# A preamble and an attention stage in another order: modulation units, squares, bias products; turns ahead of values

## The edit

In the preamble ScalarE copies the first modulation unit before it squares x, not after; TensorE computes the bias products right after the columns of unit 0, and VectorE copies them out after the first addition; the root of the norm comes after unit 2, not after unit 1. In the attention TensorE computes the turned probabilities of unit u before the values of unit u - 1; the turned compressed probabilities go to columns 128 to 384 of the PSUM tile `pc`, which holds the compressed scores, instead of `po`, which holds the outputs; the waits follow (the turn of an even unit waits for the compressed maxima of unit u + 2, the values of an even unit wait for the output copy), and ScalarE copies the output of unit u - 1 after the turned probabilities of unit u.

```diff
--- before.py
+++ after.py
@@ -596,12 +596,13 @@
                         for q in range(2):
                             wt.split_lo(dve, wt.at(q), DC)
                     ada_add(dve, ada, pt[1][:, 0, :], early, n)
-                    if n == 1:
-                        root_vector(dve, root, pr, rt5, rs)
+                    if n == 0:
                         dve.wait_ge(bi_done, 1)
                         dve.tensor_copy(bias_old[:, :, :], pb[:, 0:2, :])
                         dve.tensor_copy(bias_cmp[:, :], pb[:, 2, 0:NCMP])
                         dve.tensor_copy(strided(bias_new[:, :, :], [1, 2 * NSMP]), pb[:, 3, 0:2 * NSMP])
+                    if n == 2:
+                        root_vector(dve, root, pr, rt5, rs)
 
             @block.scalar
             def _(act):
@@ -623,14 +624,15 @@
                 act.wait_ge(lb_done, 3)
                 act.activation(strided(sm[:, 3:5, :], [1, 8]), strided(sm[:, 1:3, :], [1, 8]), ACT.Exp).then_inc(lbe_done, 1)
                 act.wait_ge(ev_done, len(jobs))
-                for c in range(DC):
-                    square(act, root, x, c, sq)
                 for n in range(len(early)):
                     if n == 3:
                         for q in range(2):
                             wt.split_hi(act, wt.at(q), DC)
                     ada_copy(act, ada, pt[0][:, 0, :], md, n)
-                    if n == 1:
+                    if n == 0:
+                        for c in range(DC):
+                            square(act, root, x, c, sq)
+                    if n == 2:
                         root_scalar(act, root, pr, rt5, rs, eps, idle)
 
             @block.tensor
@@ -663,13 +665,15 @@
                     mm.then_inc(tr_done, 1)
                 wt.credit_tensor(pe)
 
-                def unit(n):
+                def turned(n):
+                    if n >= 1:
+                        pe.wait_ge(ada.add_done, n)
+                    ada_turn(pe, ada, pt[1][:, 0, :], md, n)
+
+                def columns(n):
                     if n >= 1:
                         pe.wait_ge(ada.md_done, n)
                     ada_columns(pe, ada, pt[0][:, 0, :], ada_raw, n)
-                    if n >= 1:
-                        pe.wait_ge(ada.add_done, n)
-                    ada_turn(pe, ada, pt[1][:, 0, :], md, n)
 
                 pe.wait_ge(la_done, 1)
                 for h in range(2):
@@ -677,17 +681,21 @@
                 mm.then_inc(rev_done, 1)
                 pe.wait_ge(ev_done, len(jobs))
                 pe.wait_ge(sel_done, 4)
-                unit(0)
-                unit(1)
-                pe.wait_ge(rev_ev, 2)
-                root_tensor(pe, root, ssq, pr, rt5, mean, ident)
+                columns(0)
                 pe.wait_ge(la_done, 5)
                 for m in range(2):
                     pe.matmul(pb[:, m, :], spread[:, 0, :], old[:, m, :], start=True, stop=True)
                 pe.matmul(pb[:, 2, 0:NCMP], spread[:, 0, :], cmpc[:, :], start=True, stop=True)
                 pe.matmul(pb[:, 3, 0:2 * NSMP], spread[:, 1, :], newc[:, :], start=True, stop=True).then_inc(bi_done, 1)
-                unit(2)
-                unit(3)
+                turned(0)
+                columns(1)
+                turned(1)
+                columns(2)
+                turned(2)
+                pe.wait_ge(rev_ev, 2)
+                root_tensor(pe, root, ssq, pr, rt5, mean, ident)
+                columns(3)
+                turned(3)
 
         def norm_buffers(at):
             return sb("tmp", [P, 3, T], at=at), sb("ts", [P, DC, NSMP], at=at)
@@ -1311,6 +1319,8 @@
                         cmp = lambda g: pe.matmul(pc[:, 0, 32 * g:32 * g + nc_], q[g], kct[rows[g], NB * NCMP:NB * NCMP + nc_],
                                                   start=True, stop=True)
                         if not recent:
+                            if u >= 4:
+                                pe.wait_ge(pt_dve, u // 2 - 1)
                             cmp(0).then_inc(first_cmp, 1)
                         for g in range(GROUPS):
                             mm = pe.matmul(pss[g][:, 0, 0:w], q[g], pj[rows[g], KV0 + (4 if recent else 2), 0:w], start=True, stop=True)
@@ -1330,10 +1340,11 @@
                                 mm = pe.transpose(pts[g][:, 0, t * P:(t + 1) * P], sc[:, u % 4, g * SEQ + t * P:g * SEQ + (t + 1) * P], ident[:, :])
                         if not recent:
                             if u >= 2:
-                                pe.wait_ge(o_done, u // 2)
                                 pe.wait_ge(pt_dve, u // 2)
+                            if u + 2 < NU:
+                                pe.wait_ge(max_done, parts(u + 2) + 2)
                             for g in range(GROUPS):
-                                mm = pe.transpose(po[0:nc_, 0, (g + 1) * P:(g + 2) * P], sc[:, u % 4, 2 * SEQ + 32 * g:2 * SEQ + 32 * g + nc_], ident[:, :])
+                                mm = pe.transpose(pc[0:nc_, 0, (g + 1) * P:(g + 2) * P], sc[:, u % 4, 2 * SEQ + 32 * g:2 * SEQ + 32 * g + nc_], ident[:, :])
                         mm.then_inc(t_done, 1)
 
                     def values(u):
@@ -1342,6 +1353,8 @@
                         pe.wait_ge(pt_dve, u // 2 + 1)
                         out = [po[g * DH:(g + 1) * DH, 0, 0:P] for g in range(GROUPS)]
                         if not recent:
+                            if u >= 2:
+                                pe.wait_ge(o_done, u // 2)
                             for g in range(GROUPS):
                                 pe.matmul(out[g], vcn[0:nc_, NB, g * DH:(g + 1) * DH], pT[0:nc_, u % 2, 2 * SEQ + g * P:2 * SEQ + (g + 1) * P],
                                           start=True, stop=False)
@@ -1371,9 +1384,9 @@
                         if u + 2 < NU:
                             scores(u + 2)
                         half_tile(u)
+                        turn(u)
                         if u >= 1:
                             values(u - 1)
-                        turn(u)
                     values(NU - 1)
 
                 @block.vector
@@ -1417,7 +1430,7 @@
                         dve.wait_ge(t_done, u + 1)
                         if u >= 2:
                             dve.wait_ge(pv_done, 2 * u - 2)
-                        dve.tensor_copy(pT[0:nc_, u % 2, 2 * SEQ:], po[0:nc_, 0, P:3 * P]).then_inc(pt_dve, 1)
+                        dve.tensor_copy(pT[0:nc_, u % 2, 2 * SEQ:], pc[0:nc_, 0, P:3 * P]).then_inc(pt_dve, 1)
 
                     def evacuate(i):
                         wt.multiplied(dve, wt.at(i))
@@ -1467,12 +1480,12 @@
                     for u in range(NU):
                         if u + 1 < NU:
                             exps(u + 1)
-                        if u >= 1:
-                            outputs(u - 1)
                         i, second = divmod(u, 2)
                         if second and i + 2 < NT + len(follow):
                             wt.split_hi(act, wt.at(i + 2), DC)
                         copy_turned(u)
+                        if u >= 1:
+                            outputs(u - 1)
                     outputs(NU - 1)
 
                 wt.base += NT
```

## The program it belongs to

```
mods = (silu(c) @ ada_w[l] + ada_b[l])            # shift, scale, gate from the conditioning c
n = modulate(rmsnorm(x, norm_g[l, 0]), shift[:, 0], scale[:, 0])
x = x + 0.5 * gate[:, 0] * swiglu(n, ffn_w_in[l, 0], ffn_w_out[l, 0])
n = modulate(rmsnorm(x, norm_g[l, 1]), shift[:, 1], scale[:, 1])
qa, kva, ga, qb, fb, ib, gb, ma, mb = split(n @ w_in[l])
o_cmp = softmax(q @ k_cmp * s + bias_c) @ v_cmp   # keys compressed 32 to 1
o_sel = softmax(q @ k_sel * s + bias_s) @ v_sel
o_win = softmax(q @ k_win * s + bias_w) @ v_win
o_a = g0 * o_cmp + g1 * o_sel + g2 * o_win
... # HGRN2 mixer, merge, second SwiGLU; after the layers a last RMSNorm
```

## Where the time went without the edit

| what | us |
|---|---|
| time, median of 3 (lowest, highest) | 3229.75 (3225.5, 3232.1) |
| the profiled execution, its own time | 3228.39 |
| its span | 3226.6 |
| busy: TensorE matmul, weight load | 2988.8, 2845.1 |
| busy: VectorE, ScalarE, GpSimd | 1342.8, 967.0, 55.4 |

### Profiler output for the unedited kernel

The page is one execution under the profiler, slowest core; times in us unless marked ns, Lnnn a source line. Parts: engine busy times, 40 slices in busy tenths (PEclk is TensorE's granted clock), DMA queues, the critical chain, the costliest instruction groups (busy, mean ns, idle before and its releaser), DMA issues. The chain is left out here.

```text
span 3226.6 us, 58691 instructions
## 1 busy us (share of the span) xinstructions
PE 2988.8 (93%) x24863; PEld 2845.1 (88%) x24863; DVE 1342.8 (42%) x2775; ACT 967.0 (30%) x1593; POOL 55.4 (2%) x32
## 2 busy tenths in 40 slices
PE   6999997899789899999989999888995998899998
PEld 5999997778579899999989999887873998899997
DVE  4232334355363453333342333543653635433334
ACT  3222222344242332222232222332443313322222
POOL 0000000000030000000000000000001200000000
PEclk8999998999889899999999999999997989899999
DMA  7745225432352436232256422273216325223232
GB/s 266 233 136 179 86 86 151 115 100 60 98 145 71 132 92 229 80 91 86 82 178 205 158 85 86 82 182 108 79 34 175 92 66 159 66 87 91 86 92 68
DMA packets 525543, 378.80 MB, mean 117 GB/s; under 512 B 43780, under 2 KB 470682, under 8 KB 524004
## 3 DMA queue, kind: packets, MB, share of 16 engines
q1 hardware_dynamic: 494346, 307.24, 33.3%
q10 hardware_dynamic: 30938, 67.85, 5.8%
HBM read 344.25 MB, written 39.07 MB: 119 GB/s over the span
## 5 line engine op out<-in xcount | busy, mean ns | idle before, releaser
L202 DVE TENSOR_TENSOR w_lo<-w_raw,w_hi 128x1024 fp32r<-128x1024 f32 (+1 forms) x390 | 483.3, 1239 | 1102.9 <-ACT w_hi L197 1102.8
L197 ACT ACTIVATE w_hi<-w_raw 128x1024 fp32r<-128x1024 f32 (+1 forms) x390 | 405.7, 1041 | 1320.5 <-PE pa L214 680.2
L214 PE MATMUL pa<-nhi,w_hi 128*128 128x272 f32 x1408 | 296.8, 292 | 27.8 <-DVE nlo L257 26.0
L214 PE MATMUL pa<-nhi,w_lo 128*128 128x272 f32 x1408 | 293.0, 290 | 0.0
L214 PE MATMUL pg<-nhi,w_lo 128*128 128x272 f32 x1408 | 292.8, 290 | 0.0
L214 PE MATMUL pg<-nhi,w_hi 128*128 128x272 f32 x1408 | 292.7, 289 | 0.0
L214 PE MATMUL pa<-ghi,w_hi 128*128 128x272 f32 x1408 | 291.5, 288 | 1.3 <-DVE glo L816 1.3
L214 PE MATMUL pa<-nlo,w_hi 128*128 128x272 f32 x1408 | 292.2, 289 | 0.0
L214 PE MATMUL pg<-nlo,w_hi 128*128 128x272 f32 x1408 | 291.9, 289 | 0.0
L214 PE MATMUL pa<-ghi,w_lo 128*128 128x272 f32 x1408 | 291.4, 288 | 0.0
L214 PE MATMUL pa<-glo,w_hi 128*128 128x272 f32 x1408 | 290.2, 288 | 0.0
(11 more groups left out here) (350 smaller groups left out, 4564.4 us busy)
## 6 DMA issues: line engine op xcount, KB each, us to landing
w_raw<-in_ffn_w_in SPq DMA_DIRECT2D x352, 192.0 KB, 2.8
ada_raw<-in_ada_w ACTq DMA_DIRECT2D x26, 2048.0 KB, 9.8
w_raw<-in_w_in SPq DMA_DIRECT2D x156, 192.0 KB, 2.9
w_raw<-in_ffn_w_out SPq DMA_DIRECT2D x128, 192.0 KB, 2.7
w_raw<-in_ffn_w_in SPq DMA_DIRECT2D x176, 128.0 KB, 2.9
ada_raw<-in_ada_w SPq DMA_DIRECT2D x10, 2048.0 KB, 11.7
w_raw<-in_ffn_w_out SPq DMA_DIRECT2D x160, 128.0 KB, 2.4
w_raw<-in_w_in SPq DMA_DIRECT2D x94, 128.0 KB, 3.1
```

Source lines behind the costliest of these rows:

```text
L197: act.activation(self.hi[slot][:, 0:k, :], self.raw[slot][:, 0:k, :], ACT.Copy).then_inc(self.hi_done, 1)
L202: dve.tensor_tensor(self.lo[slot][:, 0:k, :], self.raw[slot][:, 0:k, :], self.hi[slot][:, 0:k, :].bitcast(F32), ALU.subtract).then_inc(sel ...
L214: mm = pe.matmul(out[:, half, 0:HALF], w[slot][:, k0 + n, :], x[:, n, half * HALF:(half + 1) * HALF], start=(n == 0 and w is self.hi and x ...
```

## On the chip

Change in run time: -0.47%.

| what | before | after |
|---|---|---|
| time, median (lowest, highest), 4 runs each, us | 3227.62 (3224.58, 3232.1) | 3212.04 (3210.43, 3220.12) |
| the profiled execution, its own time, us | 3228.39 | 3220.12 |
| its span, us | 3226.6 | 3218.3 |
| TensorE matmul busy, us | 2988.8 | 2985.2 |
| mean granted TensorE clock | 0.952 | 0.950 |

The ratio of after to before is 0.9953, with a 95% interval of 0.9933 to 0.9973: 15.6 us faster by the medians, 8.7 to 21.6 us by the interval. The profiled execution of after is the longest of its four.

What follows compares the result with a forecast made beforehand. The prediction took a TensorE, ScalarE and VectorE chain to bound the preamble and a nearly full TensorE the attention. Near 4.8 us from the preamble and near zero, at best 1 us, from attention made 5.5 us: 3224.2 us, range 3219 to 3229.

Steps and rivals of the forecast that it cites:

- TensorE is occupied almost without a gap, so a new order can only take away the short waits that are left.: Attention stages: TensorE taken as full, so reordering saves only short waits; sum near zero, at best 1 us.
- The output wait: Attention: turned compressed probabilities waited for the output copy, 0.2 us late, about six times in both layers, 1.2 us saved.
- The price at the head of the stage: Attention: values of unit 1 now come after the 1.90 us wait for the weighing, costing 0.4 us in each layer.
- The new wait for the compressed maxima: Attention: a wait added by the change, which may add 0.2 us where unit 1's values move behind the weighing.
- The preamble, 4.8 us.: Preamble: bias products and unit 1's columns fill TensorE's idle time; 3.5 + 3.6 - 1.6 - 0.7, near 4.8 us.
- The sum.: Whole kernel: 5.5 us less, 3224.2 us, from near 4.8 us in the preamble and near zero in attention.
- no change by over 0.2% as the likeliest case: Whole kernel: chance 0.59 of within 0.2%, 0.36 of faster by more, 0.05 of slower.
- The stated way to a slower kernel: Unit 3's weights arrive late and each attention unit loses 0.1 us to new waits, 64 times: 3231 us.

Runs made afterwards that it cites:

- The two comparisons: The changed kernel against the kernel before, timed twice: 3212.04 against 3227.62 us (ratio 0.9953), and once more 3214.92 against 3228.3 us (0.996).

## Review

### Why the prediction was wrong

**The main cause of the measured gain, which the prediction did not have.** The kernel became 15.6 us faster (3227.62 to 3212.04 us, ratio 0.9953, interval 0.9933 to 0.9973), and the larger part lies in the attention, for a reason that is not a wait. TensorE's work there has three shapes: weights of 128 x 128 (projection, turns), of 128 x 64 (values) and of 64 x 128 (scores). Before, the order in an iteration was scores, projection, values, turns: four changes of shape. After, it is scores, projection, turns, values: three, as projection and turns share the full shape. (The compressed values, 7 to 31 rows by 64 columns, add a change of their own ahead of the other values, in every second iteration and in both orders.) The compressed turns, 128 x 7 to 128 x 31, count with the full shape: between them and the other turns nothing was lost. The change that fell away had cost 0.085 us between the projection and what follows (3.194 against 3.109 us) and 0.055 to 0.06 us in the first turns behind the values, 0.145 us in each of 62 iterations, 9.0 us. With the attention part alone the kernel was 8.1 us faster (0.9973, 0.996 to 0.9986); with the values put ahead of the turns again and all else as changed, the kernel was 7.7 us slower than the changed one, and both extra times were back.

That it is the shape, and not the order, the waits or the PSUM tile, is shown by three kernels. With the values made products of 128 columns, which adds both groups of heads into one block but keeps the order of before and all waits, the projection took 3.10 us again wherever the first product of the values had 128 rows too, and the eight turns took 0.87 us; where that first product had only 7 to 31 rows, the projection kept its 3.19 to 3.205 us. And with the turns moved inside the projection the time stayed at that of the changed kernel (0.9966, 0.9951 to 0.9981), while with the values moved inside it, a fourth change of shape, the kernel lost 10.1 us. The Trainium skill, page TensorEngine Tiling (Array Packing), section Key Properties, says that going over to another tiling mode, and not merely to another tile of the same mode, drains TensorE. The traces agree in that every such step took extra time: 0.085 to 0.10 us ahead of the first product of the new shape and 0.05 to 0.12 us more behind it. The records of the weight loads show part of the reason, first in the kernel before, then in the changed one:

```profile
733.23 0.31 PEld L1351 LDWEIGHTS po<-pT,kvn 128*64 128x64 f32 x6
```

```profile
730.40 0.37 PEld L1340 LDWEIGHTS t<-ident,sc 128*128 128x128 f32 x3
```

The last product of the half tile starts at 733.02 and at 730.39 us. Where the shape stays, the next weights are loaded from 0.01 us after that start, under the running product; where it changes, from 0.21 us after it. Whether the load waits because the array is emptied first, the runs do not show.

**"TensorE is occupied almost without a gap, so a new order can only take away the short waits that are left."** This is the step that failed: it put the cost of the order itself at nothing, and that cost was 9.0 us. The profile calls TensorE busy for 99.90 of 100 us there, but the busy time is laid over modelled ends of matmuls, and a stop of 0.09 us between two starts is inside it. The same 100 us held 829 matmuls before and 850 after, both at a clock of 1.00, and the busy time of the weight loads rose from 82.91 to 86.11 us. The starts in the timeline showed it before the change: the step from the last pair of projection matmuls to the values was 0.34 us, those within the projection 0.25 us.

**The output wait, 0.2 us in about six units, 1.2 us.** Right. Two turns ahead of the compressed block took 0.472 us before; with the order of before but the compressed block moved to the tile `pc` they took 0.274 us.

**The price at the head of the stage, 0.4 us or a little more in each layer.** Right in the first layer. The values of unit 1 ran ahead of the wait for the weighing before, and behind it after; the iteration with this wait took 9.49 us before (655.21 to 664.70) and 9.90 us after (654.16 to 664.06), with the clock at 0.50 behind the wait in both. In the second layer it took 8.27 us before, at a clock of 1.00, and 9.78 us after, where the clock stood at 0.50; a second trace of the changed kernel, at 1.00, has 6.50 us there. So the clock moved this place by more than the order did. The wait of TensorE there was 1.90 us before and 2.95 us after in the first layer; that the longer wait makes the low clock more likely is not shown. The new wait for the compressed maxima, put at 0.2 us, cost nothing that could be seen: no piece of the later iterations is longer in the changed kernel than in the others.

**The preamble, 4.8 us.** The mechanism was right: the bias products and the columns of the second unit went into the time in which TensorE had stood. The size varies with the clock. In the traced pair the first product of the first SwiGLU came 3.1 us earlier (57.2 against 60.3 us), because the columns of the last unit took 3.25 us after and 1.96 us before; that loss of 1.3 us was not in the sum. Over all traces the first product came at 60.3 and 59.3 us with the old preamble and at 57.2, 54.8, 56.3, 54.9, 52.1 and 56.2 us with the new one, 4.6 us earlier in the mean. That this mean is so near the forecast is in part luck, as the new preamble alone spreads over 5.1 us. Where it came at 52.1 us, the stretch from 36 to 46 us had been granted full clock (after the DVE, ACT and POOL columns stand the clock, the DMA share and GB/s):

```profile
36.00:46.00 10.00, 6.88 (x152) 6.16 (x151) 4.52 (x12) 4.67 (x8) 0.00 (x0) 1.00 0.96 366
```

and where it came at 57.2 us, the mean granted clock from 36 to 50 us was 0.54:

```profile
36.00:50.00 14.00, 12.28 (x154) 10.97 (x153) 4.38 (x10) 4.69 (x8) 0.00 (x0) 0.54 0.70 260
```

**The sum.** Forecast were 5.5 us, 4.8 of them in the preamble and at most 1 us in the attention, and no change by over 0.2% as the likeliest case; the attention's terms as written, 1.2 less 0.8 less 0.4, make nothing, and the total took 0.7 us for them. The parts as the traces give them are 4.6 us in the preamble, 9.0 us for the changes of shape and 1.2 us for the output wait, less 0.8 us at the heads of the two stages at equal clock: 14.0 us. The two comparisons gave 15.6 us (8.7 to 21.6) and 13.4 us (7.7 to 18.1). As the preamble and the heads of the stages move by microseconds with the clock, the sum is not good to better than a few. What was missing is the 9.0 us of one term. The stated way to a slower kernel, late weights for the last unit and new waits in each iteration, did not come about: the last unit's columns began right behind the root, at 46.04 us.

### What to carry to other kernels

Where small products of several shapes take turns on a full TensorE, count the changes between full weights, column-tiled ones (64 columns) and row-tiled ones (64 rows) in one iteration, and put work of the same shape side by side; here one change fewer was worth 0.145 us an iteration, 9 us in all. Don't take a busy share of 100% as proof that order is free: subtract the starts of one group from the next in the timeline and divide by the number of instructions, and look for edges that cost more; here it was 0.34 us where 0.25 us was the rule. Before a chain of latencies is shortened in a stretch where the clock is low, ask which of its products will run at the low clock after the move.

### What the runs showed of the hardware that was not expected

- A pair of column-tiled values runs side by side, with starts 0.007 us apart: twelve take 0.81 us and sixteen 1.02 us, 0.055 us each besides a fixed 0.15 us, where twelve of full shape took 1.33 us, 0.111 us each. The fixed part is there whether turns, scores or the projection follow. It lies at the two ends: from the first pair to the second it is 0.16 us and from the last pair to what follows 0.21 us, and 0.109 us from pair to pair between. Values always have a change of shape on both sides here, so the fixed part goes with these changes.
- A change of shape cost time on both sides of the edge. Ahead of the first product of the new shape it was 0.085 us from the projection to values, 0.095 us from turns to values or scores (eight turns took 0.966 us up to the values and 0.871 us up to the compressed turns) and 0.10 us from values to turns. Behind it, it was 0.05 us in the values, 0.055 us in the turns and 0.12 us in the fp32r projection. Four small scores took 0.42 us up to the projection, behind turns as behind values (735.28 to 735.70 and 732.51 to 732.93); a change stands ahead of them in both cases, so this shows no change that is free. The step between fp32r and fp32 work of full shape cost nothing that could be seen.
- The low clock falls on different pieces of the preamble from run to run, and moved the start of the first SwiGLU by up to 5.1 us (52.1 to 57.2 us) between kernels with the same preamble. In the attention the iteration with the wait for the weighing took 6.50 us at a clock of 1.00 and 9.78 us with the clock at 0.50 behind the wait, with the same code.
